# Where the recurrent inverse places the steps of the next projection: none at level 0, more at levels 1, 3 and 4

## The chip, the cores and the metric

The kernel runs on one core of a Trainium2 chip. The metric is the device time of one execution in microseconds (us), as the median of several runs. The core has TensorE (PE, with its weight loads listed apart as PEld), VectorE (DVE), ScalarE (ACT), GpSimd (POOL) and SyncE (SP). Each engine takes its instructions in the order of the program, so an instruction that waits holds back all that stands behind it on its engine.

## The reference

One step of a decoder layer for 1024 prompt rows and 32 sample rows, width 1024: a combined input projection, an RWKV-7 branch with 16 heads of 64, a dilated attention branch, a gated merge, an MLP and an input embedding. The change lies in the RWKV-7 branch, whose recurrence is

```
S_t = S_{t-1} diag(w_t) + (S_{t-1} a_t) b_t^T + v_t k_t^T ;  y_t = S_t r_t
```

with r, k and v from the projection `z = h @ w_in` (mixed with the row before). In chunks of 64 rows the recurrence becomes dense products and the inverse of a unit lower triangular 64 by 64 matrix for each head and chunk.

## The kernel before, in words

The function `rwkv_pairs` (from L855) works through 32 units, 8 pairs of heads by 4 quads, u = 0 to 31, with q = u modulo 4. A unit is 4 chunks of 64 rows for two heads. A unit with q = 3 carries the 32 sample rows as well, so its tiles are 288 and not 256 columns wide.

On PE a unit has two parts (`unit`, from L1844). First comes `inverse` (L1740), six levels that double the size of the inverted blocks. Level 0 makes G0 and a turned copy of it. Every level i from 1 to 5 makes G_i out of X and LT (after VectorE's X of the level before), and then, once VectorE has masked G_i into Gs (L1351, called g below), W_i and WT_i (L1735), from which VectorE adds up X (L1354, x) and XT (L1356). W is left out at level 5. Then comes the chain over the 4 chunks (from L1888), which carries the state.

Between these dependent products PE does other work, and its place is written out by hand. Between G_i and W_i the function `between(i)` (L1859) issues a product of a neighbouring unit, then some steps of the projection for the unit three ahead (`fill`, L1851), and then some turned rows or the variance:

| level | product in front of the steps | steps before the change | behind the steps |
|---|---|---|---|
| 0 | decay (lora, L1646), unit u + 2 | 4 | |
| 1 | centred output, unit u - 1 | 2 | key rows of u (L1714) |
| 2 | rate (lora), unit u + 2 | 2 | value rows of u (L1721) |
| 3 | key sum, unit u + 2 | 2 | |
| 4 | | 1 | variance, unit u - 1 |
| 5 | | 3 | |

The steps come from a generator, `next_unit` (L1626). It projects k, then r, then v, 8 steps each, and all into the one accumulator `ahead` (bank 6). A step is two matmuls, which the trace records as four instructions on L1635. In front of the first step of r stands a wait for ScalarE's evacuation of k (L1102), in front of v one for that of r, and in front of k one for that of the v of the unit before:

```
for z, before in (("k", ("v", v - 1)), ("r", ("k", v)), ("v", ("r", v))):
    ...
    act_n.wait(pe, *before)
    for k in range(KT):
        for a in range(2):
            mm = nc.tensor.matmul(ahead[half[a], 0:width(v)], ...)
        if k == KT - 1:
            pe_n.done(z, mm)
        yield
```

The 24 steps of a unit are 14 in the inverse (the table FILL_INVERSE, L43) and 10 in the chain (FILL_CHAIN, L44). Units 0 to 28 have steps; the last three have no unit three ahead of them.

VectorE's order is written out as well (`doubling`, L1328, and `between`, L1529). At level 0 it makes g0 (L1337), x0 (L1339), RB, the four parts of XT, then the lerp of k (L1367) and the receptance (L1424), and only then waits for G1. Units with q = 0 have the decay of the sample state (L1522) ahead of the lerp. At level 3 its g stands behind a scan and a lerp, and at level 4 behind key_max (L1379) and a lerp. The variance on PE waits for key_max, since both use the bank `side`. ScalarE evacuates k behind the two copies of the value rows (L1200), and goes on with key_scale (L1146), which waits for GpSimd.

SP's queue brings the next pair's weights for z once the last step of z of this pair is done (`rkv`, L974).

Of the kernel before, what the change touches and what calls it, by code (L numbers as in the profile page):

```python
# [39 lines left out]
TQ = T // QUADS  # L40


FILL_INVERSE = (4, 2, 2, 2, 1, 3)  # L43
FILL_CHAIN = ((0, 0, 2), (0, 0, 2), (2, 0, 2), (0, 2, 0))  # L44
UNITS, WU = PAIRS * QUADS, QT + NS
ZEROED = 17
# [808 lines left out]
def rwkv_pairs(nc, top, hT, w_pair, shift0, s0T, vec_sb, mu1, ka1, cst, psum, low_in, low, shift_sb, out, wkv_p, wkv_s, shift_out, w_mix, mix_w, mix_in):  # L855
# [6 lines left out]
    with ExitStack() as ctx:  # L862
# [108 lines left out]
        with nc.Block() as block:  # L971
# [651 lines left out]
            def _(pe):  # L1623
# [38 lines left out]
                def key_sum(v):  # L1662

                    act_p.wait(pe, "ksq", v)
                    pe_p.done("ksum", in_halves(wide(side, v), ones2, wide(norm, v)))
# [178 lines left out]
                def unit(u):  # L1844
# [6 lines left out]
                    def fill(count):  # L1851
                        for _ in range(count):
                            next(product_ahead, None)
# [5 lines left out]
                    def between(i):  # L1859
# [6 lines left out]
                        if i == 3 and valid(v):  # L1866
                            key_sum(v)
                        fill(FILL_INVERSE[i])
                        if i == 1:
# [843 lines left out]
```

How the kernel before makes its waits and increments, by code:

```python
    def wait(self, eng, name, turn):  # L117
        eng.wait_ge(self.sem, turn * len(self.names) + ((self.first + self.ahead) * len(self.names) + self.names.index(name) + 1))
# [69 lines left out]
    def ready(self, eng, k):  # L188
        eng.wait_ge(self.normed if self.low is None else self.low_done, k + 1)
# [1 line left out]
    def scalar(self, act, arrive=None):  # L191
        nc, rinv, eps = self.nc, self.rinv, self.cst[:, CST["eps"][0]:CST["eps"][1]]
        for k in range(KT):
            if arrive is not None and k % (KT // 2) == 0:
                act.wait_ge(arrive[0][k // (KT // 2)], 16)
            if k >= 3:
                act.wait_ge(self.added, k - 2)
            nc.scalar.activation(self.sq[:, k % 2, :] if k else self.total[:, :], self.x[:, k, :], ACT.Square).then_inc(self.squared, 1)
        act.wait_ge(self.summed, 1)
        if arrive is not None:
            act.wait_ge(arrive[1], 32)
        nc.scalar.activation(thirds(rinv[:, :]), self.psum[:, 0:NT, 0:TT], ACT.Ln, scale=1.0 / D, bias=eps).then_inc(self.root, 1)
        act.wait_ge(self.root, 1)
        nc.scalar.activation(rinv[:, :], rinv[:, :], ACT.Exp, scale=-0.5).then_inc(self.root, 1)
# [1 line left out]
    def tensor(self, pe):  # L207
        ones = self.cst[:, CST["ones"][0]:CST["ones"][1]]
        pe.wait_ge(self.added, KT - 1)
        for n in range(NT):
            last = self.nc.tensor.matmul(self.psum[:, n, 0:TT], ones, self.total[:, n * TT:(n + 1) * TT], start=True, stop=True)
        last.then_inc(self.summed, 1)
```

## Time and profile before

| | |
|---|---|
| median of 3 runs | 2881.26 us (2879.94 to 2881.89) |
| the profiled execution | 2878.3 us |
| its span, first to last instruction | 2876.1 us, 2.2 us under its time |
| TensorE busy, mean granted clock | 2715.2 us (94%), 0.976 |
| VectorE, ScalarE, GpSimd busy | 1263.5, 995.0, 454.4 us |
| the recurrent units | from 538 us to about 1555 us of the span |

A busy TensorE is not TensorE at its peak: its matmuls are pipelined, and the end of each is modelled. So the working below goes by the starts of weight loads, which stand on PE's queue in the order of the program.

### The profile page before, as it was taken

How to read it: one execution, taken by the hardware profiler on the slowest of the kernel's cores; microseconds unless marked ns; L12 is line 12 of the kernel's file. 1: busy time of each engine (PE TensorE's matmuls, PEld its weight loads, DVE VectorE, ACT ScalarE, POOL GpSimd, SP SyncE). 2: the span in 40 equal slices, each digit the busy share in tenths (PEclk: the TensorE clock that was granted, in tenths of full speed). 3: DMA queues.
4: the chain of work that ended last, by engine and by line, in shares of the span. 5: the costliest groups of instructions: out<-in, count | busy, mean ns of one | idle time of the engine just before them, and what ended most of it. 6: DMA issues, size and time to landing. Idle time of an engine off the chain costs nothing. (4 is left out here: it accounts for less than half of the span.)

```text
span 2876.1 us, 63134 instructions
## 1 busy us (share of the span) xinstructions
PE 2715.2 (94%) x27386; PEld 2244.9 (78%) x27386; DVE 1263.5 (44%) x2829; ACT 995.0 (35%) x1993; POOL 454.4 (16%) x382
## 2 busy tenths in 40 slices
PE   6999978999999999999988999999999999999997
PEld 3777765566666666666655888899999999999986
DVE  2121123477777777777765101034322222222556
ACT  2122121555555555555554110123222112221453
POOL 0000000111111111211111101112222222222243
PEclk9999968999999999999987999999999999999999
DMA  3204053001010000101001111021111111111134
GB/s 156 90 8 142 8 195 123 24 4 38 3 37 22 19 28 12 38 2 38 9 19 44 48 32 48 32 97 52 52 45 48 46 44 44 51 44 44 48 118 137
DMA packets 69165, 150.07 MB, mean 52 GB/s; under 512 B 6048, under 2 KB 45216, under 8 KB 64704
## 3 DMA queue, kind: packets, MB, share of 16 engines
q1 hardware_dynamic: 65760, 137.14, 14.2%
q10 hardware_dynamic: 3168, 9.44, 1.1%
q8 instruction: 189, 3.10, 0.4%
q14 instruction: 48, 0.39, 0.0%
HBM read 130.02 MB, written 16.54 MB: 51 GB/s over the span
## 5 line engine op out<-in xcount | busy, mean ns | idle before, releaser
L2074 POOL TENSOR_TENSOR end_w_low<-end_w_raw,end_w_high 128x1024 fp32r<-128x1024 f32 x112 | 271.7, 2426 | 1041.9 <-ACT end_w_high L2242 1041.9
L1635 PE MATMUL psum<-hT,rkv_w 128*64 128x256 f32 (+1 forms) x3072 | 412.7, 395 | 10.0 <-DMA rkv_w<-in_w_pair 8.7
L154 PE MATMUL psum<-end_ff,end_w_high 128*128 128x352 f32 x1536 | 367.1, 322 | 0.0
L1635 PEld LDWEIGHTS psum<-hT,rkv_w 128*64 128x64 f32 x3072 | 213.0, 138 | 114.5 <-issue 21.4
L154 PEld LDWEIGHTS psum<-end_ff,end_w_high 128*128 128x128 f32 x1536 | 266.2, 188 | 0.0
L154 PE MATMUL psum<-end_ff,end_w_low 128*128 128x352 f32 x768 | 246.5, 321 | 0.0
L2146 PE MATMUL psum<-end_h_high,end_w_high 128*128 128x352 f32 x744 | 240.6, 323 | 0.8 <-POOL end_w_low L2074 0.8
L2242 ACT ACTIVATE end_w_high<-end_w_raw 128x1024 fp32r<-128x1024 f32 x112 | 117.8, 1052 | 355.3 <-PE psum L154 290.1
L2146 PE MATMUL psum<-end_h_high,end_w_low 128*128 128x352 f32 x744 | 240.4, 323 | 0.0
L2452 DVE TENSOR_TENSOR rwkv_out<-rwkv_out,psum 128x352 f32<-128x352 f32 x192 | 99.7, 521 | 238.0 <-PE psum L154 238.0
L2146 PE MATMUL psum<-end_h_low_rest,end_w_high 128*128 128x352 f32 x465 | 150.8, 324 | 0.0
L154 PEld LDWEIGHTS psum<-end_ff,end_w_low 128*128 128x128 f32 x768 | 144.1, 188 | 0.0
L2421 DVE TENSOR_TENSOR end_up<-end_up,psum 128x1056 f32<-128x1056 f32 x16 | 20.1, 1254 | 275.8 <-PE psum L131 260.9
L2146 PEld LDWEIGHTS psum<-end_h_high,end_w_high 128*128 128x128 f32 x744 | 140.2, 188 | 1.2 <-POOL end_w_low L2074 1.1
L2146 PEld LDWEIGHTS psum<-end_h_high,end_w_low 128*128 128x128 f32 x744 | 140.3, 189 | 0.0
L2337 ACT ACTIVATE end_up<-end_up 128x352 f32<-128x352 f32 x96 | 47.9, 499 | 241.5 <-DVE end_up L2445 241.3
L2445 DVE SCALAR_TENSOR_TENSOR end_up<-psum,end_rinv 128x352 f32<-128x352 f32 x96 | 50.4, 525 | 168.7 <-PE psum L2146 163.2
L144 PE MATMUL psum<-end_part_high,end_w_high 128*128 128x352 f32 x552 | 123.2, 331 | 1.2 <-ACT end_up L2300 1.2
L144 PE MATMUL psum<-end_part_high,end_w_low 128*128 128x352 f32 x552 | 119.0, 323 | 0.0
L144 PE MATMUL psum<-end_part_low,end_w_high 128*128 128x352 f32 x552 | 118.8, 323 | 0.0
L2300 ACT ACTIVATE end_up<-psum 128x1056 f32<-128x1056 f32 x16 | 16.8, 1051 | 287.9 <-PE psum L144 287.9
L1211 ACT ACTIVATE SP<-SU,PC 64x64 f32<-64x64 f32 x256 | 87.5, 342 | 69.6 <-DVE SU L1465 66.3
(351 smaller groups left out, 5475.5 us busy)
## 6 DMA issues: line engine op xcount, KB each, us to landing
end_w_raw<-in_w_ff SPq DMA_DIRECT2D x64, 512.0 KB, 3.3
rkv_w<-in_w_pair SPq DMA_DIRECT2D x24, 512.0 KB, 4.1
end_w_raw<-in_w_ple SPq DMA_DIRECT2D x24, 512.0 KB, 3.6
rwkv_out<-in_kc ACTq DMA_DIRECT2D x4, 2048.0 KB, 18.1
end_w_raw<-in_w_mix SPq DMA_DIRECT2D x16, 512.0 KB, 3.8
w_qk<-in_w_qk SPq DMA_DIRECT2D x3, 1536.0 KB, 7.1
w_kv<-in_w_kv SPq DMA_DIRECT2D x3, 1536.0 KB, 8.7
rwkv_out<-in_xT SPq DMA_DIRECT2D x2, 2112.0 KB, 11.2
```

Source lines behind the costliest of these rows:

```text
L144: last = nc.tensor.matmul(acc[:, n, 0:TT], a[:, k, :], b[:, k, n * TT:(n + 1) * TT], start=k == 0 and b is x_hi and a is w_hi, stop=k == k ...
L154: last = nc.tensor.matmul(acc[:, n, 0:TT], a[:, k, :], b[:, k, at], start=k == 0 and b is x_hi and a is w_hi, stop=k == kt - 1 and a is w_lo)
L1211: act_q.done(f"sp{h}{c}", nc.scalar.activation(SP[half[h], :], SV[half[h], c, h, :], ACT.Copy, scale=PC[half[h], u % 2, c:c + 1]))
L1635: mm = nc.tensor.matmul(ahead[half[a], 0:width(v)], w3[:, k, n * P + a * C:n * P + a * C + C], hT[:, k, cols(v)], start=k == 0, stop=k == ...
L2074: nc.gpsimd.tensor_tensor(w_lo[:, s, :], raw[:, s, :], w_hi[:, s, :].bitcast(F32), ALU.subtract).then_inc(split_lo, 1)
L2146: last = nc.tensor.matmul(acc[c % 2][:, n, 0:TT], a, b[:, at[n]], start=k == 0 and i == 0, stop=k == KT - 1 and i == 2)
L2242: nc.scalar.activation(w_hi[:, s, :], raw[:, s, :], ACT.Copy).then_inc(split_hi, 1)
L2300: act_m.done(f"gate{b}", nc.scalar.activation(thirds(mix_gate[:, b, :]), acc[0][:, :, 0:TT], ACT.Sigmoid))
L2337: act_s.done(f"square{c}_{n}", nc.scalar.activation(up[:, c % 2, at[n]], up[:, c % 2, at[n]], ACT.Square))
L2421: vec_m.done(f"mul{b}", nc.vector.tensor_tensor(thirds(mix_gate[:, b, :]), thirds(mix_gate[:, b, :]), acc[1][:, :, 0:TT], ALU.mult))
L2445: vec_s.done(f"relu{c}_{n}", nc.vector.scalar_tensor_tensor(up[:, c % 2, at[n]], acc[c % 2][:, n, 0:TT], 0.0, rinv[:, at[n]], ALU.max, ALU ...
L2452: vec_s.done(f"add{m}_{n}", nc.vector.tensor_tensor(x[:, m, at[n]], x[:, m, at[n]], acc[m % 2][:, n, 0:TT], ALU.add))
```

## The change

One line: the table of steps for each level.

```
-FILL_INVERSE = (4, 2, 2, 2, 1, 3)
+FILL_INVERSE = (0, 4, 2, 3, 2, 3)
```

Level 0 has no step any more, so that G1 of level 1 stands right behind the lora product of the decay. Level 1 has four steps in place of two, level 3 three in place of two, level 4 two in place of one. Levels 2 and 5 keep two and three. The sum stays 14, and the chain's steps are the same ones as before. The eighth step, which ends k, was the last of level 2 and is now the second of level 3; the ninth, which begins r, was the first of level 3 and is now its third.

## Rows read from the trace of the kernel before

**Rows 1.** The page, first line: the span.
```profile
span 2876.1 us, 63134 instructions
```

**Rows 2.** Busy time by stretch: stretch and length; busy us of each engine; granted clock, DMA.
```profile
950.00:1080.00 130.00, 124.00 (x2234) 87.31 (x2236) 93.40 (x263) 71.13 (x161) 22.63 (x32) 1.00 0.08 22
```

**Rows 3.** Timeline of VectorE, unit 15 (q = 3), levels 0 and 1: start, length (us).
```profile
1016.57 0.42 DVE L1339 TENSOR_TENSOR X<-Gs,cst_sb 128x256 f32<-128x256 f32 x1
...
1019.51 0.86 DVE L1424 TENSOR_TENSOR H<-zr,pr 64x256 f32<-64x256 f32 x2
1020.41 0.42 DVE L1351 TENSOR_TENSOR Gs<-psum,cst_sb 128x256 f32<-128x256 f32 x1
```

**Rows 4.** Timeline of PE's weight loads, unit 15, levels 0 and 1; brackets: idle before.
```profile
1016.47 1.49 PEld L1635 LDWEIGHTS psum<-hT,rkv_w 128*64 128x64 f32 x16 [0.39 <-ACT raw_v L1102]
1018.35 0.33 PEld L1735 LDWEIGHTS psum<-X,LT 64*64 64x64 f32 x16 [0.38 <-DVE XT L1343]
...
1019.01 0.79 PEld L1635 LDWEIGHTS psum<-hT,rkv_w 128*64 128x64 f32 x8
1019.88 1.18 PEld L1714 LDWEIGHTS psum<-cst_sb,BK 128*64 128x64 f32 x32
1021.12 0.32 PEld L1735 LDWEIGHTS psum<-Gs,XT 64*64 64x64 f32 x16
```

**Rows 5.** Timeline of PE's weight loads, unit 15, levels 3 and 4.
```profile
1025.44 0.32 PEld L1735 LDWEIGHTS psum<-X,LT 64*64 64x64 f32 x16 [0.23 <-DVE X L1354]
...
1026.10 0.79 PEld L1635 LDWEIGHTS psum<-hT,rkv_w 128*64 128x64 f32 x8
1027.28 0.32 PEld L1735 LDWEIGHTS psum<-Gs,XT 64*64 64x64 f32 x16 [0.39 <-DVE Gs L1351]
...
1028.29 0.32 PEld L1735 LDWEIGHTS psum<-X,LT 64*64 64x64 f32 x16 [0.23 <-DVE X L1354]
1028.68 0.20 PEld L1635 LDWEIGHTS psum<-hT,rkv_w 128*64 128x64 f32 x4
1029.06 0.25 PEld L1643 LDWEIGHTS psum<-rinv,cst_sb 128*64 128x64 f32 x4 [0.18 <-DVE norm L1379]
1029.79 0.33 PEld L1735 LDWEIGHTS psum<-Gs,XT 64*64 64x64 f32 x16 [0.48 <-DVE Gs L1351]
```

**Rows 6.** Timeline of VectorE, unit 15, levels 3 and 4.
```profile
1026.72 0.42 DVE L1351 TENSOR_TENSOR Gs<-psum,cst_sb 128x256 f32<-128x256 f32 x1
...
1029.32 0.42 DVE L1351 TENSOR_TENSOR Gs<-psum,cst_sb 128x256 f32<-128x256 f32 x1
```

**Rows 7.** Timeline of ScalarE, unit 15, level 3.
```profile
1025.67 0.37 ACT L1102 ACTIVATE raw_k<-psum 128x256 f32<-128x256 f32 x1
1027.43 0.60 ACT L1146 ACTIVATE sg<-av,ka,vec_sb 128x256 f32<-128x256 f32 x1 [1.39 <-POOL pp L1042]
```

**Rows 8.** Timeline of PE's weight loads before unit 0, projections with nothing in between.
```profile
497.30 3.25 PEld L1635 LDWEIGHTS psum<-hT,rkv_w 128*64 128x64 f32 x32 [1.06 <-issue]
501.54 3.25 PEld L1635 LDWEIGHTS psum<-hT,rkv_w 128*64 128x64 f32 x32 [0.99 <-issue]
```

**Rows 9.** Timeline of ScalarE in the same stretch.
```profile
501.04 0.39 ACT L1102 ACTIVATE raw_r<-psum 128x256 f32<-128x256 f32 x1 [3.85 <-PE psum L1635]
```

**Rows 10.** One line's instructions, L1635: count and duration, min/median/max (ns).
```profile
L1635 PE MATMUL psum<-hT,rkv_w x3072: 379/379/740, 490.2 to 1461.2; 128*64 128x256 f32 x144, 128*64 128x288 f32 x48
```

**Rows 11.** Timeline of VectorE, unit 16 (q = 0), level 1.
```profile
1054.45 0.42 DVE L1351 TENSOR_TENSOR Gs<-psum,cst_sb 128x256 f32<-128x256 f32 x1
```

**Rows 12.** Timeline of PE's weight loads, unit 16, levels 1 and 3.
```profile
1054.93 0.32 PEld L1735 LDWEIGHTS psum<-Gs,XT 64*64 64x64 f32 x16
...
1060.03 0.83 PEld L1635 LDWEIGHTS psum<-hT,rkv_w 128*64 128x64 f32 x8
1061.31 0.33 PEld L1735 LDWEIGHTS psum<-Gs,XT 64*64 64x64 f32 x16 [0.44 <-DVE Gs L1351]
```

**Rows 13.** Busy time by stretch in unit 29, which has no steps; columns as in rows 2.
```profile
1472.20:1485.80 13.60, 10.42 (x228) 7.29 (x228) 10.19 (x28) 9.09 (x19) 2.57 (x3) 1.00 0.01 2
1485.80:1499.50 13.70, 11.98 (x172) 8.91 (x174) 9.34 (x27) 3.21 (x10) 1.94 (x3) 0.50 0.00 1
```

## The prediction, made before the changed kernel ran

> **What bounds the kernel now.** I read the page first, then the busy time by stretch, then the timelines of one unit. The page gives a span of 2876.1 us [rows 1]. In the recurrent stage PE is busy 124.00 of 130 us and VectorE 93.40, at full granted clock [rows 2]. So PE has some 6 us of idle time in four units, and a change of order can win little: it pays only where it removes one of the short stalls between dependent products, and it costs where it makes one. Which engine ends each level has to be read level by level. Every unit with the same q repeats the same pattern, so I work with unit 15 (q = 3) for q = 1 to 3, and with unit 16 for q = 0.
>
> At levels 0 and 1 VectorE ends last. It shows no idle time between x0, which ends at 1016.99, and g1, which ends at 1020.83: the lerp and the receptance stand in front of g1 [rows 3]. PE does four steps from 1016.47, makes G1 at 1018.35, does two more from 1019.01 and the key rows from 1019.88, and loads W1 at 1021.12, 0.29 us after g1 [rows 4]. Elsewhere W follows g within 0.05 us: g4 ends at 1029.74, W4 starts at 1029.79 [rows 5, 6]. So PE is late by 0.24 us, and all else at these levels is VectorE's.
>
> At level 3 PE ends last by a little: g3 ends at 1027.14, and W3 is loaded at 1027.28 [rows 5, 6]. At level 4 VectorE ends last: PE waits 0.18 us for key_max ahead of the variance, and again for g4 [rows 5].
>
> **The change part by part.** *Levels 0 and 1.* The four steps leave level 0. G1 then waits for x0 and starts at 1017.04 (1016.99 and 0.05). G1 and the centred output take 0.66 us up to the steps as now (1018.35 to 1019.01), two steps take 0.87 (1019.01 to 1019.88), so four take 1.74, and the key rows 1.24 up to W1 (1019.88 to 1021.12) [rows 4]. PE is ready at 1017.04 + 0.66 + 1.74 + 1.24 = 1020.68. But g1 is still at 1020.83, since VectorE has the same work in front of it, so W1 starts at 1020.88 and not at 1021.12. The gain is 0.24 us, and not the 0.87 us of the two steps that leave these levels. The wait for the evacuation of v, 0.39 us at level 0 [rows 4], disappears behind the same g1. In a unit with q = 0, g1 ends at 1054.87 and W1 is loaded at 1054.93 already [rows 11, 12]: no gain there.
>
> *Level 2* keeps its steps and moves forward whole, by 0.24 us (by nothing where q = 0).
>
> *Level 3* is where I expect the loss. It gets one step more, and this step brings a boundary: steps seven and eight end k, the ninth begins r and must wait until ScalarE has emptied the accumulator. Before, k ended in level 2, and the evacuation at 1025.67 lay beside the value rows, W2 and G3 [rows 7]; step nine found it done. Now nothing lies between step eight and step nine. The price of exactly this stands in the trace: before unit 0 the projections of one unit follow each other with nothing in between, and the weight loads stop there for 1.06 and 0.99 us [rows 8], of which 0.39 is the evacuation [rows 9] and the rest the drain of the last matmul and the signals. ScalarE is free for it: it waits for GpSimd until 1027.43 [rows 7], so it evacuates at once and starts key_scale about 0.1 us late at most, which nothing awaits there.
>
> The sum: the steps start at 1026.10 - 0.24 = 1025.86, the loads of two take 0.79 [rows 5], the stall 1.02 (mean of rows 8), so step nine starts at 1027.67. One step takes 0.43 (half of 0.87), and W3 starts at 1028.10 in place of 1027.28: 0.82 us later, with the gain of level 1 taken off already. Ends: with the stall of 0.99 and 0.38 for the step (1028.68 to 1029.06 [rows 5]) it is 0.74; with 1.06 and the step's 0.20 of loads plus the idle 0.39 that stands ahead of W3 [rows 5], 0.20 more, it is 1.02. VectorE's g3 is long done. With q = 0 the columns are 288: 1060.03 + 0.83 + 1.05 + 0.48 = 1062.39 against 1061.31 [rows 12], so 1.08; ends 1.00 and 1.40.
>
> A page of the Trainium skill, "TensorE: Matmul & The Clock Gate", section "Single matmul latency", gives (398 + N)/2.4 ns for one matmul, an estimated 272 ns at 256 columns; the trace has 379 ns [rows 10]. By the page the stall would be 0.11 us shorter and the whole sum some 3 us smaller; the trace decides.
>
> *Level 4* gets a second step. PE then does G4, four instructions of the variance and two steps, which is what level 3 does now with the key sum: 1025.44 to 1027.28, 1.84 us from G to W, where level 4 takes 1.50 (1028.29 to 1029.79) [rows 5]. So I add 0.34. Lower end: one step of 0.43 less the idle 0.18, 0.25. Upper end: the step and a gap that no wait covers, 0.50. The wait for key_max goes; PE itself is late in its place. With q = 0, 0.38 (0.34 by 288/256).
>
> *Level 5 and the chain* keep their steps, the same ones in the same places: 14 are done by the end of level 5 either way. Behind the later levels VectorE, ScalarE and GpSimd have more time, not less. SP's weights for k are asked for one level later; the unit that uses them comes much later.
>
> *Sum.* 29 units have steps: 8 with q = 0 at 1.08 + 0.38 = 1.46 us, 21 others at 0.82 + 0.34 = 1.16. That is 11.7 + 24.4 = 36.1 us. The profiled execution took 2878.3 us, 2.2 over its span, and would take 2914.4. It lies 3.0 us under the median of the runs, so the median becomes 2881.3 + 36.1, about 2917 us. With all lower ends (0.99 and 1.30) the sum is 31, with all upper ends (1.52 and 2.0) 48.
>
> **The rivals.** *The step at level 4 costs nothing*, being covered by the waits for key_max and g4. For it: both waits stand there [rows 5]. Against it: they hold 0.18 us and a little, a step 0.43. Then 21 x 0.82 + 8 x 1.08 = 26 us, 2907 us.
>
> *The stall is hidden, and the kernel is faster.* The evacuation would have to be back before PE must leave level 3 anyway, that is for g3 at 1027.14. Only the gain of level 1 would remain, 21 x 0.24 = 5 us: 2876 us. It decides if step nine can start by about 1026.7, under 0.1 us behind the loads of step eight; the two rows at which a product follows its evacuation directly show some 1 us [rows 8].
>
> *Gain and stall cancel*: the stall is cut short to a quarter of a microsecond by something that I don't see. About 2881 us.
>
> *The clock falls.* Level 0 loses its dense work, and PE stops for a microsecond at level 3. If the granted clock went to 1.2 GHz for the four steps of level 1 in each unit, 1.74 us more each, that would be 50 us on top: 2967 us. Against it: in unit 29, levels 2 to 5 have no steps at all, PE is busy 10.42 of 13.60 us, and the clock stays at 2.4 GHz; it is at 1.2 GHz only in the chain behind, again without steps [rows 13]. The changed units stay much denser. The Trainium skill, "Perfetto Trace Analysis", section "Matmul Optimizations", says that PE scales its power with its use and that matmuls should run back to back in batches; by that rule the emptied level 0 speaks against the change, and the full clock of rows 13 shows that sparser levels than these still kept it.
>
> That the change does less than it says can be left out: the table is read by `fill` alone, and its sum is the same.
>
> **How the numbers follow.** The forecast, 2917 us, has a chance of 0.76, the free step at level 4 0.10, the clock 0.04: slower by over 0.2% (5.8 us, about what a measurement of this kernel tells from no change) 0.90. Cancelling has 0.05, the hidden stall 0.05, which is just at the bound; I give 0.04 to faster and 0.06 to the same. The range takes in the forecast's ends (2912 to 2929) and the free step (2907), so 2905 to 2930.
>
> **What would show it.** In the changed profile, level 3 of each unit should show eight weight loads on L1635, an idle time of about 1 us that ends with ScalarE's raw_k, and four more; ScalarE's raw_k should start right behind the eighth step, idle before it. W1 should start 0.05 us behind g1. Level 4's variance should show no wait for key_max. Periods of units should grow by about 1.2 us, and 1.5 with q = 0. I am wrong if step nine shows no wait, if g1 comes earlier than now against g0, or if the clock of the stage is under 1.

## The result and the profile after

The changed kernel takes 2913.89 us (median of 4 runs, 2912.4 to 2915.12), the kernel before 2880.6 us (4 runs, 2875.19 to 2881.89). The ratio is 1.012, with a 95% interval from 1.0108 to 1.0133: slower by 1.2%, 33.3 us by the medians. The profiled execution took 2912.4 us, with a span of 2910.3 us against 2876.1 [rows 1].

The first thing to read is the stretch in the middle of the recurrent units, with the columns of [rows 2]: PE is busy 119.76 and no longer 124.00 of 130 us, with fewer matmuls, and the granted clock is still 1.00.

```profile
950.00:1080.00 130.00, 119.76 (x2166) 84.63 (x2162) 90.73 (x256) 68.91 (x156) 20.44 (x31) 1.00 0.07 21
```

The second is the list of what the weight loads of L1635 (the projection's steps) waited for, from the view of one line. Its columns are the releaser, the idle time in us, and how often.

```profile
  ACT raw_k L1102: 37.7, 54
  issue: 33.5, 58
...
  ACT raw_r L1102: 1.6, 3
  ACT raw_v L1102: 0.4, 1
```

The same view of the trace before has, for the first of them:

```profile
  ACT raw_k L1102: 1.4, 3
```

ScalarE's evacuation of k ended 3 waits and now ends 54. The times count PE's and PEld's idle time together, so they are a pointer and no price. The timeline of unit 15 has the price. First the weight loads at levels 0 and 1, which answer to [rows 4]:

```profile
1035.37 0.32 PEld L1735 LDWEIGHTS psum<-X,LT 64*64 64x64 f32 x16 [0.95 <-DVE X L1339]
1035.76 0.20 PEld L1643 LDWEIGHTS psum<-yb,centre 128*64 128x64 f32 x4
1036.03 1.66 PEld L1635 LDWEIGHTS psum<-hT,rkv_w 128*64 128x64 f32 x16
1037.75 1.18 PEld L1714 LDWEIGHTS psum<-cst_sb,BK 128*64 128x64 f32 x32
1039.21 0.32 PEld L1735 LDWEIGHTS psum<-Gs,XT 64*64 64x64 f32 x16 [0.29 <-DVE Gs L1351]
```

and VectorE's g0 and g1, as in [rows 3], with the g0 of the trace before (the row at 1016.11), which stands just ahead of those rows:

```profile
1016.11 0.42 DVE L1337 TENSOR_TENSOR Gs<-psum,cst_sb 128x256 f32<-128x256 f32 x1 [0.29 <-PE psum L1755]
...
1034.43 0.42 DVE L1337 TENSOR_TENSOR Gs<-psum,cst_sb 128x256 f32<-128x256 f32 x1 [0.29 <-PE psum L1755]
...
1038.74 0.42 DVE L1351 TENSOR_TENSOR Gs<-psum,cst_sb 128x256 f32<-128x256 f32 x1
```

G1 waits for x0. W1 follows g1 (1038.74 + 0.42 = 1039.16) by 0.05 us, after 0.29 us of idle time: VectorE now ends these levels, and its g1 has not moved (it starts 4.31 us after its g0, before 4.30). Then levels 3 and 4, as in [rows 5]:

```profile
1043.54 0.33 PEld L1735 LDWEIGHTS psum<-X,LT 64*64 64x64 f32 x16 [0.23 <-DVE X L1354]
...
1044.20 0.79 PEld L1635 LDWEIGHTS psum<-hT,rkv_w 128*64 128x64 f32 x8
1045.93 0.20 PEld L1635 LDWEIGHTS psum<-hT,rkv_w 128*64 128x64 f32 x4 [0.94 <-ACT raw_k L1102]
1046.51 0.33 PEld L1735 LDWEIGHTS psum<-Gs,XT 64*64 64x64 f32 x16 [0.38 <-issue]
...
1047.52 0.32 PEld L1735 LDWEIGHTS psum<-X,LT 64*64 64x64 f32 x16 [0.23 <-DVE X L1354]
1047.91 0.63 PEld L1635 LDWEIGHTS psum<-hT,rkv_w 128*64 128x64 f32 x8
1048.61 0.36 PEld L1643 LDWEIGHTS psum<-rinv,cst_sb 128*64 128x64 f32 x4
1049.36 0.32 PEld L1735 LDWEIGHTS psum<-Gs,XT 64*64 64x64 f32 x16 [0.38 <-DVE Gs L1351]
```

Two steps, then 0.94 us without a weight load, then the ninth step, then W3. ScalarE in the same stretch, as in [rows 7], waits for the eighth step and then evacuates:

```profile
1045.49 0.39 ACT L1102 ACTIVATE raw_k<-psum 128x256 f32<-128x256 f32 x1 [1.63 <-PE psum L1635]
1045.77 0.59 ACT L1146 ACTIVATE sg<-av,ka,vec_sb 128x256 f32<-128x256 f32 x1
```

So the 0.94 us are 0.50 from the end of the eighth step's loads (1044.99) to the start of the evacuation, 0.39 of evacuation, and 0.05 to the next load. In all 29 units this stop is 0.94 us with q = 2 and 3, 1.00 with q = 1 and 1.02 with q = 0. VectorE shows who pays: its x3 waited 0.67 us before and waits 1.81 now.

```profile
1027.81 0.42 DVE L1354 TENSOR_TENSOR X<-psum,X 128x256 f32<-128x256 f32 x1 [0.67 <-PE psum L1735]
...
1047.04 0.42 DVE L1354 TENSOR_TENSOR X<-psum,X 128x256 f32<-128x256 f32 x1 [1.81 <-PE psum L1735]
```

At level 4 the wait of the variance for key_max, 0.18 us in [rows 5], is gone, and W4 follows G4 by 1.84 us (1049.36 - 1047.52) where it was 1.50.

The same can be read for every unit, as its lateness against the kernel before, counted from the unit's own g0 (L1337) in the two timelines. Means of units 4 to 28 in us, no unit more than about 0.01 us off its mean:

| q (units) | end of x1 | end of x3 | end of x4 | whole unit |
|---|---|---|---|---|
| 0 (7) | -0.01 | +1.21 | +1.70 | +1.70 |
| 1 (6) | -0.26 | +0.97 | +1.25 | +1.25 |
| 2 (6) | -0.24 | +0.92 | +1.26 | +1.25 |
| 3 (6) | -0.23 | +0.91 | +1.24 | +1.24 |

Level 5 and the chain add nothing. With unit 0 (+0.08) the 29 units with steps add 0.1 + 7 x 1.70 + 21 x 1.25 = 38.2 us. The span grows by 34.2 us only: the stage starts 0.6 us earlier, units 29 and 30, which have no steps, take 2.2 us less, and unit 31 with all that follows takes 1.2 us less. None of these holds a step that was moved, and they move by as much in runs that leave them alone as well: in the nine experiments below the stage starts between 0.7 us earlier and 4.5 us later, and units 29 and 30 together take between 2.3 us less and 1.2 us more.

### The profile page after: what moved, and what is told of

The parts are those of the page before. It is cut to its first block and busy times, and to the rows that moved or that the text cites. A ratio compares the mean times of both kernels' runs of the same rounds, so it can differ in the third digit from the quotient of the medians.

```text
span 2910.3 us, 63134 instructions
## 1 busy us (share of the span) xinstructions
PE 2713.3 (93%) x27386; PEld 2241.6 (77%) x27386; DVE 1262.3 (43%) x2829; ACT 995.8 (34%) x1993; POOL 450.2 (15%) x382
## 5 line engine op out<-in xcount | busy, mean ns | idle before, releaser
L1635 PE MATMUL psum<-hT,rkv_w 128*64 128x256 f32 (+1 forms) x3072 | 412.3, 395 | 25.1 <-ACT raw_k L1102 15.6
L1635 PEld LDWEIGHTS psum<-hT,rkv_w 128*64 128x64 f32 x3072 | 212.9, 138 | 131.3 <-issue 33.5
```

Source lines behind the costliest of these rows:

```text
L1635: mm = nc.tensor.matmul(ahead[half[a], 0:width(v)], w3[:, k, n * P + a * C:n * P + a * C + C], hT[:, k, cols(v)], start=k == 0, stop=k == ...
```

## The experiments

My theory: the eighth and ninth step now lie in one level with nothing in between, so that PE stands still while the last matmul drains and ScalarE empties the one accumulator; the rest is the second step at level 4, and level 1 gives back 0.24 us. The main rival: steps at the late levels cost their own matmul time, wherever the boundary between k and r lies. Each ratio below is against the kernel before, run on the same chip in turn with it.

**k ends with level 3.** As the changed kernel, with one step moved from level 3 to level 4.

```
-FILL_INVERSE = (0, 4, 2, 3, 2, 3)
+FILL_INVERSE = (0, 4, 2, 2, 3, 3)
```

> The table is (0, 4, 2, 2, 3, 3): as the changed kernel, but one step moves from level 3 to level 4, so that k ends with the last step of level 3 and r begins in level 4, with W3, WT3 and G4 in between. Levels 3 and 4 together still hold five steps. Theory (the boundary is the price): the stall of 0.94 us goes, level 3 takes W3 back to about 0.2 us ahead of its place in the kernel before, and level 4 grows by some 0.43 us more: about 0.7 us less per unit than the changed kernel, 29 units, 20 us, so 2893 to 2896 us. Rival (steps at the late levels cost what they cost, wherever the boundary lies): the time of the changed kernel, 2914 us.

It took 2895.76 us against 2877.41, ratio 1.0062 (1.0045 to 1.0079), so about half of the loss is gone; by the timeline the 29 units take 21.2 us less than in the changed kernel, where 20 were expected. Weight loads of unit 15, levels 3 and 4:

```profile
1034.82 0.79 PEld L1635 LDWEIGHTS psum<-hT,rkv_w 128*64 128x64 f32 x8
1036.00 0.32 PEld L1735 LDWEIGHTS psum<-Gs,XT 64*64 64x64 f32 x16 [0.39 <-DVE Gs L1351]
...
1037.40 1.06 PEld L1635 LDWEIGHTS psum<-hT,rkv_w 128*64 128x64 f32 x12
1038.53 0.36 PEld L1643 LDWEIGHTS psum<-rinv,cst_sb 128*64 128x64 f32 x4
1039.28 0.32 PEld L1735 LDWEIGHTS psum<-Gs,XT 64*64 64x64 f32 x16 [0.38 <-issue]
```

There are five steps in the two levels, as in the changed kernel, one of them a level later, and no stall. The unit is 0.53 us longer than before, not 1.24 (q = 3), and 0.97, not 1.70, where q = 0. The rival falls: with as many steps in the two levels together, the boundary put between them in place of inside one is worth 0.7 us per unit.

**The boundary alone, put into level 3 of the kernel before.**

```
-FILL_INVERSE = (4, 2, 2, 2, 1, 3)
+FILL_INVERSE = (4, 2, 1, 3, 1, 3)
```

> The table is (4, 2, 1, 3, 1, 3): the kernel before, with one step moved from level 2 to level 3, so that k ends with the first of the three steps of level 3. Levels 0, 1, 4 and 5 are those of the kernel before. Theory: weight loads stop for about 0.95 us between the first and the second step of level 3, and W3 comes 1.1 us later (1.35 where q = 0), while level 2 gains 0.05 at most: 21 x 1.07 + 8 x 1.3 = 33 us, 2914 us. Rival (a step at level 3 costs its own 0.43 us and no more): 11 us, 2892 us.

It took 2908.57 us against 2877.41, ratio 1.011 (1.0093 to 1.0128). The timeline has the same stall, after the first step of the level and not the second:

```profile
1042.75 0.36 PEld L1635 LDWEIGHTS psum<-hT,rkv_w 128*64 128x64 f32 x4
1044.05 0.63 PEld L1635 LDWEIGHTS psum<-hT,rkv_w 128*64 128x64 f32 x8 [0.94 <-ACT raw_k L1102]
1045.07 0.32 PEld L1735 LDWEIGHTS psum<-Gs,XT 64*64 64x64 f32 x16 [0.39 <-issue]
```

Units are 1.06 to 1.13 us longer: 1.09 to 1.13 where 1.07 was expected, but 1.06 with q = 0 where 1.3 was, since there level 3 takes 1.22 us and not 1.35, and level 2 gives back 0.16 and not 0.05. One step moved from level 2 to level 3, with levels 0, 1, 4 and 5 untouched, makes a loss nearly as large as that of the whole change (31.2 us by the medians). The rival's 11 us are far off.

**Other work between the two steps.** The changed kernel with the key sum issued behind the eighth step.

```
                         if i == 3 and valid(v):
-                            key_sum(v)
-                        fill(FILL_INVERSE[i])
+                            fill(2), key_sum(v)
+                        fill(FILL_INVERSE[i] - (2 if i == 3 else 0))
```

> The changed kernel, with the key sum at level 3 issued between the eighth and the ninth step and not ahead of the seventh: the same work, but 0.27 us of it lies beside the evacuation. Theory: the idle time of PE's weight loads between the two steps falls from 0.94 to about 0.6 us, and W3 comes 0.27 us earlier in each of 29 units: 8 us less than the changed kernel, 2906 us. Rival (the step itself is the price, or something else ends level 3): no change, 2914 us.

It took 2904.1 us, ratio 1.0091 (1.0074 to 1.0107), some 8 us under the changed kernel's ratio (0.0029 of 2878). The stall falls from 0.94 to 0.51 us:

```profile
1040.17 0.63 PEld L1635 LDWEIGHTS psum<-hT,rkv_w 128*64 128x64 f32 x8
1040.88 0.36 PEld L1643 LDWEIGHTS psum<-norm,cst_sb 128*64 128x64 f32 x4
1041.74 0.20 PEld L1635 LDWEIGHTS psum<-hT,rkv_w 128*64 128x64 f32 x4 [0.51 <-ACT raw_k L1102]
1042.33 0.32 PEld L1735 LDWEIGHTS psum<-Gs,XT 64*64 64x64 f32 x16 [0.39 <-issue]
```

From the end of the eighth step's loads to the ninth step it is 0.94 us as before (1040.80 to 1041.74), and the key sum now lies in it. The unit is 0.43 us shorter than in the changed kernel (q = 3), more than the 0.27 that I had expected: the gain is the time that the four instructions of such a product take in a row of steps (0.43), and not that of its weight loads alone. By units that is 12.9 us in all. That the ratios give the 8 us that I had forecast is luck: each has an interval of some 4 us to either side, and their difference takes in both numbers.

**Level 0 emptied, nothing else.**

```
-FILL_INVERSE = (4, 2, 2, 2, 1, 3)
+FILL_INVERSE = (0, 6, 2, 2, 1, 3)
```

> The table is (0, 6, 2, 2, 1, 3): the kernel before, with its four steps of level 0 moved into level 1, and nothing else. The boundary stays at the end of level 2. Theory: PE starts G1 when x0 is done, 1.3 us earlier than before, but all six steps and the key rows now stand behind it, so W1 comes 0.43 us later (0.94 us of idle time at level 0 against 0.39 before, and no work to fill it): 29 units, 12 us, 2893 us. Rival (an early G1 is worth something by itself, VectorE takes it up sooner): no loss, 2876 to 2881 us.

It took 2889.98 us, ratio 1.0045 (1.0029 to 1.0062). PE loads no weights for 0.95 us ahead of G1, and W1 comes late:

```profile
1023.83 0.32 PEld L1735 LDWEIGHTS psum<-X,LT 64*64 64x64 f32 x16 [0.95 <-DVE X L1339]
1024.22 0.20 PEld L1643 LDWEIGHTS psum<-yb,centre 128*64 128x64 f32 x4
1024.49 2.52 PEld L1635 LDWEIGHTS psum<-hT,rkv_w 128*64 128x64 f32 x24
...
1028.33 0.32 PEld L1735 LDWEIGHTS psum<-Gs,XT 64*64 64x64 f32 x16
...
1027.19 0.42 DVE L1351 TENSOR_TENSOR Gs<-psum,cst_sb 128x256 f32<-128x256 f32 x1
```

W1 stands 0.72 us behind the end of g1 (1027.61), where it was 0.29 in the kernel before. Units are 0.37 to 0.42 us longer. So an early G1 is worth nothing by itself. The changed kernel escapes this loss only because it takes two steps out of these levels.

**A step from level 5 to level 4.** A first version for less time than the kernel before, and the price of a step at level 4.

```
-FILL_INVERSE = (4, 2, 2, 2, 1, 3)
+FILL_INVERSE = (4, 2, 2, 2, 2, 2)
```

> The table is (4, 2, 2, 2, 2, 2): the kernel before, with one step moved from level 5 to level 4. No boundary moves. Theory: level 4 grows by the 0.34 us that the changed kernel showed there (0.49 where q = 0) and level 5, where PE ends last by 0.8 us, shrinks by 0.43: about 0.07 us less per unit, 2 us or less in all, no change that the runs can tell. Rival (a step at level 4 is free, covered by the waits for key_max and g4): 12 us less than before.

It took 2877.25 us against 2878.71, ratio 0.9997 (0.9988 to 1.0006), no difference that the runs can tell. In the timeline level 4 grows by 0.34 us (0.48 with q = 0, 0.27 with q = 1) and level 5 gives 0.20 to 0.48 back. Units 1 to 28 are 0.8 us shorter in all, too little for the runs to tell. The step at level 4 is not free.

**The centred output moved to level 0.**

```
-                        if i == 1 and valid(p):
+                        if i == 0 and valid(p):
                             centred_output(p)
```

> The kernel before with its own table, and the centred output issued at level 0, between the lora product and the first step, and not at level 1 behind G1. Theory: the first step of a unit begins k and waits 0.39 us at level 0 for the evacuation of v; the centred output fills this wait, and level 1 loses its 0.27 us, so that PE is ready for W1 at about g1: W1 0.24 us earlier where q is 1 to 3, nothing where q = 0. 21 to 24 units, 5 us less than before (0.17%). Rival (levels 0 and 1 are VectorE's, and the 0.24 us was an artefact of the weight loads' records): no change.

It took 2880.02 us against 2878.71, ratio 1.0001 (0.9992 to 1.001). No unit from 4 to 28 moved by more than 0.01 us, and the timeline of unit 15 says why:

```profile
1016.84 0.20 PEld L1643 LDWEIGHTS psum<-yb,centre 128*64 128x64 f32 x4 [0.39 <-issue]
1017.11 1.66 PEld L1635 LDWEIGHTS psum<-hT,rkv_w 128*64 128x64 f32 x16
```

The centred output, which does not wait for the evacuation of v, stands behind the same 0.39 us as the first step did [rows 4]. So the bracket there named the wrong cause: the gap was not made by a wait for ScalarE. The rival had the time right, but not its reason: the 0.24 us are no artefact, since x1 does end 0.23 to 0.26 us earlier in the changed kernel. With the table of the run before it, the same edit had the expectation

> Both edits of the two runs above, the centred output at level 0 and the table (4, 2, 2, 2, 2, 2). Theory: the two add up, since they lie at different levels: 5 to 7 us less than before, 0.2%. Rival: as in the two runs.

and took 2876.29 us, ratio 0.9995 (0.9986 to 1.0004): no difference either.

**The lora product behind the steps.** If not the evacuation, then what? In the timelines of the kernel before, weights that follow a product of 256 columns come 0.38 to 0.39 us after the last load where their height changes (64 rows to 128 or back; 0.44 us after a product of 288 columns), and about 0.07 us after it where it stays at 128 and nothing else holds them. So I put the lora product, 64 rows high as G1 is, next to G1.

```
-                        if i == 0 and valid(v):
-                            decay(v)
...
                         fill(FILL_INVERSE[i])
+                        if i == 0 and valid(v):
+                            decay(v)
```

> The kernel before with its own table; at level 0 the lora product of the decay is issued behind the four steps and not ahead of them. Theory, from the last runs: the 0.39 us of idle weight loads at level 0 is no wait for the evacuation of v, but a gap that stands wherever a product of 256 columns is followed by weights of another height (64 rows, as the lora product and G, against 128, as the steps). Behind the steps the lora product stands next to G1, both 64 rows high, so one of the two gaps of level 0 goes: PE is ready for W1 by g1, and W1 comes 0.24 us earlier where q is 1 to 3. 21 to 24 units, 5 us less than before (0.17%). Rival (the gap belongs to the wait for the evacuation of v, as the bracket in the timeline has it): the first step still waits, and nothing is gained.

It took 2882.8 us against 2878.56, ratio 1.0015 (1.0006 to 1.0024): a small loss where I had expected a small gain.

```profile
1020.92 0.38 ACT L1102 ACTIVATE raw_v<-psum 128x256 f32<-128x256 f32 x1
...
1021.35 1.49 PEld L1635 LDWEIGHTS psum<-hT,rkv_w 128*64 128x64 f32 x16 [0.22 <-ACT raw_v L1102]
1023.23 0.14 PEld L1643 LDWEIGHTS psum<-low,lora_w 64*64 64x64 f32 x2 [0.39 <-issue]
1023.25 0.14 PEld L1735 LDWEIGHTS psum<-X,LT 64*64 64x64 f32 x2
1023.28 0.14 PEld L1643 LDWEIGHTS psum<-low,lora_w 64*64 64x64 f32 x2
1023.30 0.67 PEld L1735 LDWEIGHTS psum<-X,LT 64*64 64x64 f32 x14
```

One of the two gaps did go: the first step starts 0.09 us after g0 starts, not 0.37, and 0.05 us after ScalarE's evacuation of v ends (1020.92 + 0.38 = 1021.30), so the evacuation holds it now for what is left. But G1's loads take twice as long, 0.67 us for 14 where 16 took 0.33, and the units are 0.13 to 0.26 us longer. Taken together this fits a gap of 0.39 us that is no lost time as a whole, because the lora product's own 256 columns stream in it; that is my reading of the rows, and no run isolates it. The rows show one thing more: the loads of G1 and of the lora product, both 64 rows high, start in turn, so the starts of weight loads do not everywhere keep the order of the program. The same edit with the table (4, 2, 2, 2, 2, 2):

> The same edit with the table (4, 2, 2, 2, 2, 2), which alone took 1 us or so from the units. Theory: both add up, 6 us less than before, 0.2%. Rival: as above, 1 us.

It took 2879.38 us against 2878.56, ratio 1.0001 (0.9992 to 1.001). No version beat the kernel before by more than the runs can tell.

Not tried: an accumulator of its own for r, which should take the wait away. The units use all eight banks, so it would need another layout of the banks.

## Why the prediction was right

Forecast 2917 us in a range of 2905 to 2930; measured 2913.89. The growth was 36.1 us by the sum and 33.3 by the medians. The mechanism was right, level by level. That the total came so near is in part luck: a unit with steps lost more than I had forecast (1.25 us for 1.16, with q = 0 1.70 for 1.46), and unit 0 and the stretches without steps took off again what that added.

- *Levels 0 and 1*: forecast 0.24 us gained with q = 1 to 3, nothing with q = 0; measured 0.23 to 0.26 and 0.01. W1 stands 0.05 us behind g1, as forecast. That VectorE's g1 would not move was the step that decided, and level 0 emptied alone shows its other side.
- *Level 3*: forecast 0.82 us of lateness, measured 0.91 to 0.97; with q = 0 forecast 1.08, measured 1.21. The mechanism is shown by the two runs that move the boundary, out of the level and into it. Its terms were off in both directions: the stall, taken as 1.02 from the rows before unit 0, is 0.94 (1.00 with q = 1), and the ninth step, taken as 0.43 of streaming, takes 0.58 up to W3 (0.20 of loads and the gap of 0.38). I had this longer step as the upper end and should have taken it: W3 is 64 rows high and stands behind a step of 128. With q = 0 I had 1.05 and 0.48, where 1.02 and 0.64 were measured; no row stood behind the 1.05, nor behind the ends 1.00 and 1.40. And step nine of the kernel before found the evacuation done only just: in unit 15 it ended at 1026.04 [rows 7] and the step's loads started at 1026.10 [rows 5], 0.06 us later, where behind the stall of the changed kernel they start 0.05 later. Level 3 had hardly any slack for a later end of k.
- *Level 4*: forecast 0.34, measured 0.27 to 0.34; with q = 0 forecast 0.38, measured 0.48. The row of level 3 was the right pattern. That key_max's wait goes is seen.
- *Level 5 and the chain*: nothing, as forecast.
- *The sum*: the units with steps gave 38.2 us where I had 36.1. The spans differ by 4.0 us less than that, through the stretches that hold no step of the change: the last three units, the start of the stage, and the work after it. Unit 0, which I counted as the others with q = 0, lost only 0.08 us; why is open, but its length is unsteady (1.0 us less in the run with the centred output, in which no unit from 4 to 28 moved).
- *The price of one matmul*: the figure that the prediction takes from the Trainium skill ("TensorE: Matmul & The Clock Gate", section "Single matmul latency") is given for a bf16 matmul, and these are f32 [rows 10], so its 272 ns is no figure for this kernel; the sum did not use it.
- *The rivals*: the free step at level 4 falls with the table of units. The hidden stall and the cancelling fall with the 0.94 us in the timeline. The clock stayed at 1.00 in the stretch shown, and from 540 to 1460 us as a whole, so this rival falls too. With it falls the reading that the emptied level 0 speaks against the change by the Trainium skill's rule of back to back batches ("Perfetto Trace Analysis", section "Matmul Optimizations"): PE was busy 119.76 of 130 us and kept 2.4 GHz. [Rows 13] alone could not settle it, since the clock fell to 1.2 GHz in the stretch right behind the one that had kept it.
- *Wrong, without weight in the sum*: that the 0.39 us at level 0 was a wait for the evacuation of v. I took it from the bracket of [rows 4]; the run with the centred output shows that it was none.

## What to carry to other kernels

Where one accumulator serves products in turn, the boundary between two of them costs the drain, the evacuation and the signals, here 0.94 to 1.02 us, less the time of other work that stands between them on the same queue (0.51 us was left with one product there); a table that deals out steps by count has to be read for where the products end. Work that is moved away from a level helps only as far as the engine that ends this level lets it: the two steps that left levels 0 and 1 were worth 0.87 us of PE and gained 0.24, and nothing with q = 0. A releaser named in a bracket is a guess until other work put in the same place has been seen to start earlier.

## What the runs showed of the hardware that was not expected

Weight loads that change from tiles of 64 rows to tiles of 128, or back, came at least 0.38 us after the last load of a product of 256 columns, and 0.44 us after one of 288, also where nothing else held them; where the height stayed at 128 they came about 0.07 us after it. The lora product ahead of the steps, the steps ahead of G1, W3 or WT5, and the gate ahead of the chain's product all show it. The run with the lora product behind the steps suggests that this gap is mostly the product's own streaming, since removing one of the two gaps at level 0 won nothing. Whether the array waits for the columns to pass before its tiles change was not measured by itself.
